# 160 bytes left empty in front of the hid buffer of a two-layer kernel

### Which function is being tuned?

```python
def sq_relu_mlp(h, w1, w2):
    return jnp.square(jax.nn.relu(h @ w1)) @ w2
...
def swiglu(h, w_gate, w_up, w_down):
    return (jax.nn.silu(h @ w_gate) * (h @ w_up)) @ w_down
...
    for layer in range(DEPTH_2):
        h = rms_norm(x, mix_norm_g[layer])
        ...
        h = rms_norm(x, ffn_norm_g[layer])
        x = x + swiglu(h, ffn_w_gate[layer], ffn_w_up[layer], ffn_w_down[layer])
    return rms_norm(x, final_norm_g)
```

### What does the change do?

Before `hid` is allocated, the address moves on by 160 bytes in each partition. `hid`, `y`, `xr`, `tmp`, `rs`, `conv_tmp`, `coef` and all views laid over them (`z`, `hf`, `conv_in` and others) lie 160 bytes higher. `raw`, `xin`, `w_hi` and `w_lo` stay. No instruction is added, removed or put elsewhere.

```diff
         w_hi = gm("w_hi", [P, SLOTS, UK * UN], F32R)
         w_lo = gm("w_lo", [P, SLOTS, UK * UN], F32R)
+        HID_SHIFT = 160
+        gm.at += HID_SHIFT
         hid_at = gm.at
         hid = gm("hid", [P, KT, 2 * TOK], F32R)
         y_at = gm.at
```

### What did one profiled run look like?

One profiled execution on the slowest core, in us unless ns is written; L12 is line 12 of the kernel. 1 busy time (PEld: TensorE's weight loads), 2 busy tenths in 40 slices (PEclk: granted clock), 3 DMA queues, 4 the chain that ended last, 5 costly groups with the idle time before them and its releaser, 6 DMA issues.

```text
span 3400.7 us, 53983 instructions
## 1 busy us (share of the span) xinstructions
PE 3194.0 (94%) x22409; PEld 2761.7 (81%) x22409; DVE 2123.6 (62%) x1834; ACT 1436.9 (42%) x1559; POOL 325.1 (10%) x227
## 2 busy tenths in 40 slices
PE   5787789799999999799799999999989999999998
PEld 3455578688888888699698888888989888888888
DVE  7668855665556556769666655655655656566555
ACT  4446644443333333366344434433334443443343
POOL 2979710000000000000000000000000000000000
PEclk7889989999999999899899999999999999999999
DMA  9998975445555555355255565555534555555552
GB/s 293 295 317 252 253 263 183 136 157 191 190 189 186 185 185 189 109 185 180 81 171 182 196 197 186 185 186 185 186 118 163 189 192 187 188 172 203 189 185 87
DMA packets 351036, 643.32 MB, mean 189 GB/s; under 512 B 21599, under 2 KB 50359, under 8 KB 350519
## 3 DMA queue, kind: packets, MB, share of 16 engines
q1 hardware_dynamic: 309952, 561.42, 50.4%
q10 hardware_dynamic: 40951, 79.98, 7.1%
HBM read 637.29 MB, written 4.06 MB: 189 GB/s over the span
## 4 chain that ended last, share of the span: by engine, by line
PE 86%; DMA 4%; DVE 3%; ACT 2%; POOL 2%; issue 1%; SPq 1%; ACTq 0%; DVEq 0%; POOLq 0%
PE acc L469 43%; PE acc L470 27%; PE acc L466 5%; PE acc L467 5%; DMA raw<-in_w_mod_dram 2%; PE acc L1385 1%; DMA r_scratch<-rw 1%; ACT u L1639 1%; DMA tw<-r_scratch 1%; POOL cpow L2038 1%; PE acc L1477 1%; POOL ptmp L2038 1%; PE acc L1460 1%; PE acc L581 0%; PE acc L1444 0%
## 5 line engine op out<-in xcount | busy, mean ns | idle before, releaser
L920 DVE TENSOR_TENSOR w_lo<-raw,w_hi 128x2048 fp32r<-128x2048 f32 x484 | 1105.9, 2291 | 970.5 <-ACT w_hi L702 970.3
L702 ACT ACTIVATE w_hi<-raw 128x2048 fp32r<-128x2048 f32 x484 | 924.0, 1914 | 1178.6 <-PE acc L470 1178.5
L469 PE MATMUL acc<-hid,w_hi 128*128 128x512 f32 x3840 | 1357.2, 399 | 0.0
L470 PE MATMUL acc<-xin,w_lo 128*128 128x256 f32 x3968 | 1112.6, 280 | 0.0
L470 PE MATMUL acc<-hid,w_lo 128*128 128x256 f32 x3840 | 1078.3, 281 | 0.0
L469 PE MATMUL acc<-xin,w_hi 128*128 128x512 f32 x2496 | 869.4, 393 | 8.8 <-DVE xin L945 8.8
L469 PEld LDWEIGHTS acc<-hid,w_hi 128*128 128x128 f32 x3840 | 721.5, 188 | 179.8
L470 PEld LDWEIGHTS acc<-xin,w_lo 128*128 128x128 f32 x3968 | 748.3, 189 | 0.0
L470 PEld LDWEIGHTS acc<-hid,w_lo 128*128 128x128 f32 x3840 | 725.3, 189 | 0.1
L469 PEld LDWEIGHTS acc<-xin,w_hi 128*128 128x128 f32 x2496 | 470.1, 188 | 113.2 <-issue 9.2
L466 PE MATMUL acc<-xin,w_hi 128*128 128x256 f32 x1472 | 414.5, 282 | 8.3 <-DVE xin L945 8.3
(11 more groups left out here) (280 smaller groups left out, 2147.1 us busy)
## 6 DMA issues: line engine op xcount, KB each, us to landing
raw<-in_ffn_w_gate_dram SPq DMA_DIRECT2D x88, 1024.0 KB, 5.2
raw<-in_ffn_w_up_dram SPq DMA_DIRECT2D x88, 1024.0 KB, 5.2
raw<-in_ffn_w_down_dram SPq DMA_DIRECT2D x88, 1024.0 KB, 5.0
raw<-in_w_mod_dram ACTq DMA_DIRECT2D x76, 1024.0 KB, 10.2
raw<-in_w_mlp_in_dram SPq DMA_DIRECT2D x64, 1024.0 KB, 5.2
raw<-in_w_mlp_out_dram SPq DMA_DIRECT2D x64, 1024.0 KB, 5.0
raw<-in_s_w_glu_dram SPq DMA_DIRECT2D x32, 1024.0 KB, 5.4
raw<-in_ab_w_in_dram SPq DMA_DIRECT2D x32, 1024.0 KB, 5.3
```

The costliest lines, as they stand in the source:

```text
L469: pe.matmul(bank, w_hi[:, slot, w], operand[:, kt, :], start=first, stop=False)
L470: ins = pe.matmul(bank[:, 0:TOK], w_lo[:, slot, w], operand[:, kt, 0:TOK], start=False, stop=last)
L702: act.activation(w_hi[:, slot, :], raw[:, slot, :, :].rearrange("p k n -> p (k n)"), ACT.Copy).then_inc(hi_ready, 1)
L920: dve.tensor_tensor(w_lo[:, slot, :], raw[:, slot, :, :].rearrange("p k n -> p (k n)"), w_hi[:, slot, :].bitcast(F32), SUB).then_inc(lo_re ...
```

### How long did it take before?

| what | value |
|---|---|
| median of 3 runs (lowest to highest) | 3405.81 us (3405.27 to 3408.66) |
| profiled execution, its span | 3400.7 us |
| PE busy | 3194.0 us (94%) |
| PEld (weight loads) busy | 2761.7 us (81%) |
| DVE busy | 2123.6 us (62%) |
| ACT busy | 1436.9 us (42%) |
| POOL busy | 325.1 us (10%) |
| mean granted TensorE clock | 0.970 of full speed |
| HBM traffic over the span | 189 GB/s |

### What was expected?

TensorE, always busy in hid stretches, was taken to bound the kernel; 3840 hid pairs gaining 6.6 ns each give 25 us, from near 3406 to 3381 us, range 3374 to 3404 us.

### Faster or slower?

The kernel now needs 0.73% less time.

The changed kernel takes 3379.01 us (median of 4 runs, 3372.59 to 3383.86) against 3405.54 us of the kernel before in the same comparison (3404.69 to 3408.66). The ratio is 0.9927, with a 95% interval of 0.9915 to 0.9939; by the medians it is 26.5 us less.

A forecast was written before the change was run, and what follows sets the result against it.

The forecast's parts named there:

- What is left is where the operand lies: Matmuls on hid against xin: weights, clock and engines are the same, so the operand's address makes 353.2 against 346.6 ns.
- the step at the passage from xin to hid: TensorE's timeline before: pairs go from 346.6 ns on xin to 353.2 ns on hid, right where the tile changes.
- the 32 bytes past a multiple of 64: Old start of hid; xin starts at a multiple of 64, and the gap puts hid at xin's place modulo 512.
- The sum: Hid matmuls take xin's pace: 3840 pairs times 6.6 ns, 25 us.
- The way in which the time would stay the same: Rival for hid matmuls: something other than address modulo 512, such as coarser distance to weights; near 3406 us, chance 0.16.
- TensorE sets the pace, and the rest is off the path: Hid stretches: TensorE busy 50.00 of 50 us, no idle before hid matmuls; DVE and ACT mostly off the path.
- put nothing down for the buffers that move with hid: Views moving with hid: worked on by DVE and ACT, mostly off the path, so no time was counted.

### Why was the prediction right, and where its reason fell short?

The prediction was 3381 us, in a range of 3374 to 3404 us; the kernel took 3379.01 us. It said that hid matmuls are on the path that sets the end and would take the pace of xin matmuls, 346.6 instead of 353.2 ns a pair, 25 us over 3840 pairs. A pair is one product with `w_hi` and one with `w_lo` for the same piece of weight, and its pace is the distance of successive starts. That is what the trace after shows: 346.7 ns a pair on hid, and 25.7 us less between the first and the last hid matmul.

**The main cause.** The pairs on hid took 353.3 ns in nearly all of the kernel before and 346.7 ns after the change, and TensorE is on the path throughout: that is 25 of the 26.5 us. What sets the pace is not the operand's own address alone but where the moving operand lies relative to the weight tiles. Counted as operand start minus weight start modulo 512 bytes, the runs give:

| distance | tile and kernel | ns a pair |
|---|---|---|
| 0 | hid before; hid with the 160 bytes put behind it; hid and xin with weights and hid moved together by 160 bytes | 353.2 to 353.4 or 346.7 to 347.1, by stretch |
| 32 | hid with the weights moved by 32 and hid by 64 bytes | 346.7 |
| 64 | hid with a gap of 64 bytes; xin with the weights moved by 96 bytes | 348.9 or 353.4, by stretch |
| 96 | hid with a gap of 96 bytes | 350.0 |
| 128 | xin with the weights moved by 32 bytes | 351.1 |
| 160 | xin before and after; hid after; hid moved by 256 and the weights by 96 bytes | 346.7 |

The change took hid from distance 0 to 160, which xin already had, and at 160 the pairs on both tiles ran at 346.7 ns wherever they lay. The strongest signs come from moving the weights. With the weights moved by 96 and hid by 256 bytes hid kept its old place modulo 256 and became as fast as in the change, while xin, not moved at all, went from 346.7 to 348.9 and 353.4 ns. With the weights moved by 32 bytes xin was at 351.2 ns before hid had been an operand at all.

The distance does not settle the pace alone. At 0 and at 64 two paces occur at one distance. With weights and hid moved together by 160 bytes, hid had the address of the change and its old distance 0, and in the profiled execution (3385.20 us) all its pairs but the first of each feed-forward part ran at 346.7 ns; of ten executions five ended near there, and four at 3401.66 to 3405.07 us, the time of the kernel before. So the runs show that at distance 160 pairs had the short pace only, and that at the old distance both paces occur. What decides between them there was not isolated, nor whether hid's own address has a part in it. The distances 32 and 160, equal modulo 128, gave the same pace, so a period shorter than 512 bytes is not excluded either.

**"What is left is where the operand lies."** Half right. The prediction read the step at the passage from xin to hid as a matter of the operand's own address, and pointed to the 32 bytes past a multiple of 64. With a gap of 96 bytes hid was at a multiple of 64 and the pair still took 350.0 ns. With the weights moved by 32 bytes, hid stayed 32 bytes past a multiple of 64 and took 346.7 ns. The step fails there. The sum held all the same, because equal places modulo 512 are equal distances to the weights: this change could not tell the two readings apart. As far as the reason goes, the hit was luck.

**The way in which the time would stay the same.** The prediction said that if the distance to the weights in a coarser pattern were the cause, the time would stay near 3406 us. For a pattern of up to 2048 bytes that was a slip. The pieces of a weight tile lie 512 bytes apart, four to a row of 2048, so over the pieces hid with the gap meets the same distances as xin, and this cause promised the same 25 us. Only for a coarser pattern was it a way to stay at 3406 us.

**"TensorE sets the pace, and the rest is off the path."** Right as to TensorE. The paces in the traces give the size of the measured gains against the kernel before (3402.44 or 3402.81 us on the same chip). With the gap of 96 bytes 3.2 ns over 3840 pairs is 12.3 us, measured 12.4 us. With the 160 bytes put behind hid a mean of 351.5 ns gives 6.5 us, measured 5.0 us. With the weights moved by 96 and hid by 256 bytes 25.0 us won on hid and 10.7 us lost on xin (4.3 ns over 2496 pairs) give 14.3 us, measured 15.3 us.

In two kernels the pairs alone say too much, because xin also gets 1472 pieces of weight as three products of 256 columns. The mean distance of starts of such pieces, short waits included, was 357.2 ns before. With the weights moved by 32 and hid by 64 bytes it was 360.3 ns: 25.0 us won on hid, 11.0 us lost on xin's pairs and 4.5 us on these pieces give 9.5 us, measured 8.2 us. With weights and hid moved together it was 363.1 ns: 24.7 us won on hid and 8.7 us lost give 16.0 us, and the profiled execution was 17.6 us below the median of before; the median of all ten was only 12.5 us below, for the slower group. With the gap of 64 bytes hid's pairs promise 11 us, and the median was 7.7 us lower; there the profiled execution is the lowest of ten.

The prediction put nothing down for the buffers that move with hid. Moved alone, without hid, they gained 5.0 us, and by way of TensorE: 480 pairs on hid in each of the two feed-forward parts ran at 346.7 instead of 353.4 ns. On VectorE and ScalarE nothing changed: the fold into `tmp` took 2283 ns before the change and 2284 ns after, ScalarE's operation from `tmp` into hid 1061 ns in both.

**What stayed hidden.** The mean rows, 399 against 393 ns, look like one fixed cost of hid. For all but 64 of the 3840 pairs the pace was indeed 353.3 ns. But the first 32 pairs of each feed-forward part on hid ran at about 347 ns in the kernel before as well; then two products on `conv_tmp` came between, and after them the stream ran at 353.4 ns.

The Trainium skill, "SBUF — State Buffer", in the table of the section "A bandwidth-pool intuition that's wrong (but worth ruling out)", gives TensorE a second independent read port for weight loads. Read alone, that row lets one expect that the place of the weights does not matter to the moving operand. The traces here show that it matters: with the weights moved by 32 bytes and xin left where it was, xin's pairs went from 346.7 to 351.1 ns.

What stays open is the mechanism. The runs show that the relation of the two operands matters to the pace, and that the same matmuls on the same addresses can run at two paces, all at full granted clock. They do not show what in the memory or in TensorE makes it so, nor whether the rule repeats after 512 bytes beyond the cases of the table.

### What carries over to other kernels?

When the same matmul takes two paces on two operand tiles, compare the starts of successive matmuls in the timeline, stretch by stretch, before blaming the tile: a mean of 399 ns here covered two paces at one address. Try a few distances between the moving operand and the weight tiles; copying the distance of the tile that runs fast gained 0.7% here and cost 160 bytes. Every shift of buffers tried here moved this kernel, by 5.0 to 26.5 us at the median, the one behind hid included. So where another edit to such a kernel shifts buffers too, look at the pace of the matmuls before crediting a small gain to the edit.

### What did the hardware show that was not expected?

With a gap of 64 bytes in front of hid, at full granted clock (2.4 GHz) and with TensorE busy 70.00 of 70 us, the same loop body on the same addresses ran at 353.4 ns a pair in one round and 348.9 ns in the next, and held each pace over the whole stretch. With weights and hid moved together by 160 bytes, one kernel gave two groups of executions, 3384 to 3387 us and 3402 to 3405 us, and one between.

The longer paces are patterns that repeat. In the kernel before, successive `w_hi` products on hid start 361, 349 and 350 ns apart, over and over from 790 to 850 us; on xin they start 346 or 347 ns apart. At 2.4 GHz three pairs at 346.7, 348.9, 351.1 and 353.3 ns take 2496, 2512, 2528 and 2544 cycles, steps of 16. The pace of 350.0 ns alternates between 351 and 349 ns; two such pairs take 1680 cycles where 346.7 ns gives 1664. The three-product pieces on xin, at distance 160 before and after, also have two paces: 352 ns at the median in some stretches and 357 ns in others.
